# An SSM stage whose weights for each channel group are prepared in pieces between scan iterations, from two sets of buffers

**Trace summary.** One profiled execution on the slowest core, in us unless ns is written; L12 is line 12 of the kernel. 1 busy time (PEld: TensorE's weight loads), 2 busy tenths in 40 slices (PEclk: granted clock), 3 DMA queues, 4 the chain that ended last, 5 costly groups with the idle time before them and its releaser, 6 DMA issues.

```text
span 3050.0 us, 30372 instructions; the slowest of 8 cores (3010.6 to 3050.0 us)
## 1 busy us (share of the span) xinstructions
PE 1472.6 (48%) x8064; PEld 793.4 (26%) x8064; DVE 1292.7 (42%) x2780; ACT 786.3 (26%) x1979; POOL 446.7 (15%) x755
## 2 busy tenths in 40 slices
PE   1577124233142243245254445471557888782397
PEld 0233023123141241122131223220223333331143
DVE  2442354545645542644719265201333444441022
ACT  2222112212122122223332333441112443441011
POOL 0000013022031230222322222100000000000000
PEclk9988556556555556565575655555778998996699
DMA  6110100000000001666375456202333222222332
GB/s 140 63 51 33 26 14 1 11 4 1 14 1 0 1 1 15 186 131 171 111 142 198 75 179 138 43 1 56 96 97 37 25 25 28 26 24 50 55 106 95
DMA packets 98548, 188.35 MB, mean 62 GB/s; under 512 B 56950, under 2 KB 58134, under 8 KB 90170
## 3 DMA queue, kind: packets, MB, share of 16 engines
q0 software_dynamic: 70240, 124.79, 19.7%
q1 hardware_dynamic: 28140, 61.63, 7.2%
HBM read 218.70 MB, written 25.42 MB: 80 GB/s over the span
## 4 chain that ended last, share of the span: by engine, by line
PE 32%; DVE 25%; issue 16%; DMA 11%; ACT 9%; POOL 4%; DVEq 1%; ACTq 0%; POOLq 0%; SPq 0%
PE dpx L877 5%; PE fpa L826 5%; DVE s_prod L651 5%; PE fpg L829 4%; DMA s_vb<-cache_v,s_idx 3%; PE opx L770 3%; DMA wdb<-w_down 3%; PE py L413 2%; PE s_pso L691 2%; PE pq L1088 2%; PE psO L552 2%; PE psS L534 2%; DVEq L92 1%; DMA s_kt<-cache_k,s_idx 1%; ACT cbuf L837 1%
## 5 line engine op out<-in xcount | busy, mean ns | idle before, releaser
L413 PE MATMUL py<-hrb,wC 128*128 128x128 bf16 x256 | 101.2, 453 | 338.4 <-ACT hib L393 338.4
L552 PE MATMUL psO<-vA,eE 128*128 128x129 bf16 x1088 | 161.2, 289 | 182.3 <-POOL eE L549 161.5
L546 ACT ACTIVATE eE<-psS 128x512 bf16<-128x512 f32 (+1 forms) x320 | 167.1, 534 | 288.7 <-PE psS L534 274.3
L877 PE MATMUL dpx<-wdb,mT 128*128 128x512 bf16 (+1 forms) x748 | 165.3, 383 | 102.6 <-DMA wdb<-w_down 100.4
L829 PE MATMUL fpg<-hn2T,wgb 128*128 128x512 bf16 (+1 forms) x880 | 175.9, 339 | 75.5 <-DVE abuf L835 68.5
L826 PE MATMUL fpa<-hn2T,wab 128*128 128x512 bf16 (+1 forms) x880 | 202.4, 375 | 8.7 <-ACT cbuf L837 7.8
L651 DVE TENSOR_TENSOR s_prod<-s_kt,s_qbc 128x2048 f32<-128x2048 f32 x64 | 148.3, 2318 | 69.1 <-DMA s_kt<-cache_k,s_idx 69.1
L552 PEld LDWEIGHTS psO<-vA,eE 128*128 128x128 bf16 x1088 | 87.5, 121 | 287.6 <-issue 282.5
L534 PE MATMUL psS<-qT,kT 64*128 64x512 bf16 (+1 forms) x320 | 154.8, 503 | 3.7 <-DMA o_hims<-ost 3.7
L653 DVE TENSOR_REDUCE s_sc<-s_prod 128x32 f32<-128x2048 f32 x64 | 146.3, 2286 | 7.0 <-DVE s_prod L651 0.5
L413 PEld LDWEIGHTS py<-hrb,wC 128*128 128x128 bf16 x256 | 49.3, 193 | 354.0 <-issue 354.0
(11 more groups left out here) (283 smaller groups left out, 2822.4 us busy)
## 6 DMA issues: line engine op xcount, KB each, us to landing
xt<-xp SPq DMA_DIRECT2D x16, 512.0 KB, 4.4
oxt<-xp SPq DMA_DIRECT2D x16, 512.0 KB, 5.5
xscr<-oxt SPq DMA_DIRECT2D x16, 512.0 KB, 3.7
dxt<-xscr SPq DMA_DIRECT2D x16, 512.0 KB, 4.9
o_yp<-dxt SPq DMA_DIRECT2D x16, 512.0 KB, 3.0
wab<-w_up POOLq DMA_DIRECT2D x22, 256.0 KB, 4.4
wgb<-w_up POOLq DMA_DIRECT2D x22, 256.0 KB, 4.5
wdb<-w_down POOLq DMA_DIRECT2D x22, 256.0 KB, 3.6
```

Of the source, the lines that this page charges most:

```text
L413: S.op("pe", lambda e: e.matmul(o_ap, lhsT=wC[c][:, pl, r_ + 1, :], rhs=hX[j][:, :], start=(pl == 0 and r_ == 0 and c == 0), stop=False, s ...
L546: S.op("act", lambda e: e.activation(out=eE[j][:, qlo:512], in_=psS[j][:, qlo:512], func=AF.Exp), reads=[R_S[j]], writes=[R_E[j]])
L552: S.op("pe", lambda e: e.matmul(accO(qt), lhsT=eE[j][:, qt * 128:(qt + 1) * 128], rhs=vA[:, kb, h, :], start=(kb == 0 and qt in (0, 3)), s ...
L877: S.op("pe", lambda e: e.matmul(px[j][:n, hf, :], lhsT=mT[:, fc, c0:c0 + n], rhs=wdb[:, fc, hf * 512:(hf + 1) * 512], start=(fc == 0), sto ...
```

**Old kernel.**

- time, median of 3: 3042.31 us (3038.5 to 3043.61)
- the profiled execution: 3051.72 us, its span 3050.0 us
- spans of the 8 cores: 3010.6 to 3050.0 us
- granted TensorE clock, mean: 0.68 to 0.69 of full
- busy: PE, DVE, ACT, POOL: 48%, 42%, 26%, 15%
- state-space stage: about 316 to 1193 us

**Task.**

```python
dt = exp(log_dt); mag = exp(a_re * dt)
lb = mag * (cos(a_im * dt) + 1j * sin(a_im * dt))      # per group and state
bb = (lb - 1) / a * b                                  # (32 groups, 64 states, 16 channels)
h[t] = lb * h[t-1] + bb @ u[t]                         # complex scan over 2048 positions
y = Re(c @ h) + d * u
z = gelu(y); z = z * sigmoid(z @ w_glu)
# outputs also: the last h of the prompt, and h after one step for 4 decode rows a core
```

**Patch.** The buffers of `prep` are there twice, chosen by `q % 2`. `prep` is a generator: its complex products are on GpSimd in place of VectorE (the negated one as two operations), the sine tables have scratch tiles of their own, the raw `b` and `c` weights share one pair of tiles, so that `c` is loaded after the first product, and it yields after each half product, transpose group, `KK` matrix and table. `prep(0)` runs whole ahead of the loop; `prep(q + 1)` is advanced by three steps behind each iteration of channel group `q`, and what is left of it is run at the group's end. The state outputs are staged in tiles that `prep` used, behind a barrier, and stored by 10 DMAs in place of 4.

```diff
-            wB = [sb("wB%d" % c, [128, 4, 4, 128], BF16, pm) for c in range(2)]
-            wC = [sb("wC%d" % c, [128, 4, 5, 128], BF16, pm) for c in range(2)]
-            KK = sb("KK", [128, 4, 128], BF16, pm)
-            R_wB, R_wC, R_KK = Res("wB"), Res("wC"), Res("KK")
+            wB_ = [[sb("wB%d%d" % (qq, c), [128, 4, 4, 128], BF16, pm) for c in range(2)] for qq in range(2)]
+            wC_ = [[sb("wC%d%d" % (qq, c), [128, 4, 5, 128], BF16, pm) for c in range(2)] for qq in range(2)]
+            KK_ = [sb("KK%d" % qq, [128, 4, 128], BF16, pm) for qq in range(2)]
+            R_wB_ = [Res("wB%d" % qq) for qq in range(2)]
+            R_wC_ = [Res("wC%d" % qq) for qq in range(2)]
+            R_KK_ = [Res("KK%d" % qq) for qq in range(2)]
             braw = [sb("braw%d" % c, [128, 4, 128], F32, pm) for c in range(2)]
-            craw = [sb("craw%d" % c, [128, 4, 128], F32, pm) for c in range(2)]
+            craw = braw
...
-            etc = sb("etc", [128, 4, 128], F32, pm)
-            ets = sb("ets", [128, 4, 128], F32, pm)
-            R_et = [Res("et%d" % k) for k in range(4)]
+            etc_ = [sb("etc%d" % qq, [128, 4, 128], F32, pm) for qq in range(2)]
+            ets_ = [sb("ets%d" % qq, [128, 4, 128], F32, pm) for qq in range(2)]
+            R_et_ = [[Res("et%d%d" % (qq, k)) for k in range(4)] for qq in range(2)]
             eki = sb("e_ki", [128, 128], I32, pm)
+            esc = [sb("esc%d" % k, [128, 128], F32, pm) for k in range(5)]
+            R_esc = Res("esc")
...
             def prep(q):
                 qs = slice(4 * q, 4 * q + 4)
+                wB, wC, KK, R_wB, R_wC, R_KK = wB_[q % 2], wC_[q % 2], KK_[q % 2], R_wB_[q % 2], R_wC_[q % 2], R_KK_[q % 2]
+                etc, ets, R_et = etc_[q % 2], ets_[q % 2], R_et_[q % 2]
                 cb = lambda row: col[:, row, qs].unsqueeze(2).to_broadcast([128, 4, 128])
                 S.dma("sp", lambda e: e.dma_start(out=braw[0][:], in_=L["bcol_re"][:, qs, :]), "z_b", writes=[R_raw])
                 S.dma("sp", lambda e: e.dma_start(out=braw[1][:], in_=L["bcol_im"][:, qs, :]), "z_b", writes=[R_raw])
+
+                def cplx(o_re, o_im, R_o, x_re, x_im, R_x, rr_, ri_, neg_im=False):
+                    S.op("pool", lambda e: e.tensor_tensor(out=tq[0][:], in0=x_re, in1=cb(rr_), op=ALU.mult), reads=[R_x, R_col], writes=[R_tq])
+                    S.op("pool", lambda e: e.tensor_tensor(out=tq[1][:], in0=x_im, in1=cb(ri_), op=ALU.mult), reads=[R_x, R_col], writes=[R_tq])
+                    S.op("pool", lambda e: e.tensor_tensor(out=o_re, in0=tq[0][:], in1=tq[1][:], op=ALU.subtract), reads=[R_tq], writes=[R_o])
+                    yield
+                    S.op("pool", lambda e: e.tensor_tensor(out=tq[0][:], in0=x_im, in1=cb(rr_), op=ALU.mult), reads=[R_x, R_col, R_o], writes=[R_tq])
+                    S.op("pool", lambda e: e.tensor_tensor(out=tq[1][:], in0=x_re, in1=cb(ri_), op=ALU.mult), reads=[R_x, R_col, R_o], writes=[R_tq])
+                    if neg_im:
+                        S.op("pool", lambda e: e.tensor_tensor(out=tq[0][:], in0=tq[0][:], in1=tq[1][:], op=ALU.add), reads=[R_tq], writes=[R_tq])
+                        S.op("pool", lambda e: e.tensor_scalar(out=o_im, in0=tq[0][:], scalar1=-1.0, scalar2=None, op0=ALU.mult), reads=[R_tq], writes=[R_o])
+                    else:
+                        S.op("pool", lambda e: e.tensor_tensor(out=o_im, in0=tq[0][:], in1=tq[1][:], op=ALU.add), reads=[R_tq], writes=[R_o])
+                    yield
+                yield from cplx(bbf[0][:], bbf[1][:], R_bbf, braw[0][:], braw[1][:], R_raw, 13, 14)
                 S.dma("sp", lambda e: e.dma_start(out=craw[0][:], in_=L["cpad_re"][:, qs, :]), "z_b", writes=[R_raw])
                 S.dma("sp", lambda e: e.dma_start(out=craw[1][:], in_=L["cpad_im"][:, qs, :]), "z_b", writes=[R_raw])
-
-                def cplx(o_re, o_im, R_o, x_re, x_im, R_x, rr_, ri_, neg_im=False):
-                    S.op("dve", lambda e: e.tensor_tensor(out=tq[0][:], in0=x_re, in1=cb(rr_), op=ALU.mult), reads=[R_x, R_col], writes=[R_tq])
-                    S.op("dve", lambda e: e.tensor_tensor(out=tq[1][:], in0=x_im, in1=cb(ri_), op=ALU.mult), reads=[R_x, R_col], writes=[R_tq])
-                    S.op("dve", lambda e: e.tensor_tensor(out=o_re, in0=tq[0][:], in1=tq[1][:], op=ALU.subtract), reads=[R_tq], writes=[R_o])
-                    S.op("dve", lambda e: e.tensor_tensor(out=tq[0][:], in0=x_im, in1=cb(rr_), op=ALU.mult), reads=[R_x, R_col, R_o], writes=[R_tq])
-                    S.op("dve", lambda e: e.tensor_tensor(out=tq[1][:], in0=x_re, in1=cb(ri_), op=ALU.mult), reads=[R_x, R_col, R_o], writes=[R_tq])
-                    if neg_im:
-                        S.op("dve", lambda e: e.scalar_tensor_tensor(out=o_im, in0=tq[0][:], scalar=-1.0, in1=tq[1][:], op0=ALU.mult, op1=ALU.subtract),
-                             reads=[R_tq], writes=[R_o])
-                    else:
-                        S.op("dve", lambda e: e.tensor_tensor(out=o_im, in0=tq[0][:], in1=tq[1][:], op=ALU.add), reads=[R_tq], writes=[R_o])
-                cplx(bbf[0][:], bbf[1][:], R_bbf, braw[0][:], braw[1][:], R_raw, 13, 14)
                 S.op("act", lambda e: e.activation(out=pcb[0][0][:], in_=bbf[0][:], func=AF.Copy), reads=[R_bbf], writes=[R_pcb[0]])
                 S.op("act", lambda e: e.activation(out=pcb[0][1][:], in_=bbf[1][:], func=AF.Copy), reads=[R_bbf], writes=[R_pcb[0]])
                 for k in (1, 2, 3):
-                    cplx(pcb[k][0][:], pcb[k][1][:], R_pcb[k], bbf[0][:], bbf[1][:], R_bbf, *LBK[k])
+                    yield from cplx(pcb[k][0][:], pcb[k][1][:], R_pcb[k], bbf[0][:], bbf[1][:], R_bbf, *LBK[k])
...
                         S.op("act", lambda e: e.activation(out=wB[c][:, :, k, :], in_=ptb[:], func=AF.Copy), reads=[Rp], writes=[R_wB])
+                        yield
...
-                    cplx(wC[0][:, :, m, :], wC[1][:, :, m, :], R_wC, craw[0][:], craw[1][:], R_raw, *LBK[m], neg_im=True)
+                    yield from cplx(wC[0][:, :, m, :], wC[1][:, :, m, :], R_wC, craw[0][:], craw[1][:], R_raw, *LBK[m], neg_im=True)
...
                     S.op("act", lambda e: e.activation(out=KK[:, tau, :], in_=pkk[:, :], func=AF.Copy), reads=[Rpk], writes=[R_KK])
+                    yield
                 for pl in range(4):
                     pr_ = 4 * q + pl
-                    S.op("dve", lambda e: e.tensor_scalar(out=w_r[0][:], in0=tr1[:, 0:128], scalar1=col[:, 22, pr_:pr_ + 1],
-                                                          scalar2=None, op0=ALU.mult), reads=[R_tr1, R_col], writes=[R_w[0]])
-                    scr = dict(a=tt[0][:], ki=eki[:], kf=tt[1][:], m=tt[2][:], y=tt[3][:])
-                    sincos(S, "dve", ets[:, pl, :], etc[:, pl, :], w_r[0][:], scr, 128, R_et[pl], R_et[pl], R_tt, [R_w[0]], None)
+                    S.op("dve", lambda e: e.tensor_scalar(out=esc[4][:], in0=tr1[:, 0:128], scalar1=col[:, 22, pr_:pr_ + 1],
+                                                          scalar2=None, op0=ALU.mult), reads=[R_tr1, R_col], writes=[R_esc])
+                    scr = dict(a=esc[0][:], ki=eki[:], kf=esc[1][:], m=esc[2][:], y=esc[3][:])
+                    sincos(S, "dve", ets[:, pl, :], etc[:, pl, :], esc[4][:], scr, 128, R_et[pl], R_et[pl], R_esc, [R_esc], None)
+                    yield
...
-            prep(0)
+            for _ in prep(0):
+                pass
+            pg = prep(1)
             stA(0, *its[0])
             for n, itx in enumerate(its):
                 nxt = its[n + 1] if n + 1 < len(its) else None
@@ -442,8 +463,16 @@
                 stB(n, *itx)
                 stC(n, *itx)
                 stD(n, *itx)
+                if pg is not None:
+                    for _ in range(3):
+                        if next(pg, "end") == "end":
+                            pg = None
+                            break
                 if nxt is not None and nxt[0] != itx[0]:
-                    prep(nxt[0])
+                    if pg is not None:
+                        for _ in pg:
+                            pass
+                    pg = prep(nxt[0] + 1) if nxt[0] + 1 < 4 else None
                     stA(n + 1, *nxt)
...
+            S.barrier()
             pst = py[0]
-            ost = sb("ost", [16, 2 + 2 * NSC, 128], F32, pm)
+            _ot = (braw[0], braw[1], bbf[0])
+            oslot = lambda k: _ot[k // 4][0:16, k % 4, :]
             R_ost = Res("ost")
...
-                S.op("dve", lambda e: e.tensor_copy(out=ost[:, k, :], in_=pst[0:16, 0:128]), reads=[R_py[0]], writes=[R_ost])
-            S.dma("sp", lambda e: e.dma_start(out=L["o_hre"], in_=ost[:, 0, :]), "z_o", reads=[R_ost])
-            S.dma("sp", lambda e: e.dma_start(out=L["o_him"], in_=ost[:, 1, :]), "z_o", reads=[R_ost])
-            S.dma("sp", lambda e: e.dma_start(out=L["o_hres"].rearrange("s q m -> q s m"), in_=ost[:, 2:2 + NSC, :]), "z_o", reads=[R_ost])
```

(11 more changed lines are left out.)

**Forecast.** GpSimd was taken to become the limit in the iterations holding products. First prep +37, three hidden preps +39 and stores +3 sum to +79 us, discounted to +50: 3092 us, between 3015 and 3140.

**Outcome.** The edit cost 2.1% of the run time.

| | before | after |
|---|---|---|
| time, median | 3044.96 us (10 runs) | 3107.31 us (9 runs, 3102.04 to 3133.34) |
| ratio, 95% interval | 1 | 1.0213 (1.0186 to 1.0239) |
| span of the profiled execution | 3050.0 us | 3101.5 us |

What follows compares the result with a forecast made beforehand.

Steps and rivals of the forecast that it cites:

- three preps of 75 us: Borders between channel groups: the change takes three preps off the path, 3 x 75 = 225 us.
- The cost of a product on GpSimd: Complex products of prep: 1.2 to 1.7 us per 128x512 two-input operation, about 75 us a prep against 38 on VectorE.
- The first prep, which nothing covers: Ahead of the scan loop: the first prep stays exposed with its products on GpSimd, +37 us.
- a prep in pieces exposes more than it cost at the border: Scan iterations: each hidden prep exposes 88 us against 75 at the border, 3 x 13 = +39 us.
- The products on GpSimd: First eight iterations of a group: 75 us of GpSimd work hides only some 17, leaving 58 us exposed.
- The sine and cosine tables: Between scan iterations: tables land two to an iteration and wait on ScalarE, +20 us per hidden prep.
- Transposes and `KK`: Between scan matmuls on TensorE: they add +10 us per hidden prep.
- The output stores behind a barrier: State output stores: placed behind a new barrier, they cost +3 us.
- The step that failed: Whole sum: +79 us discounted to +50, since pieces of GpSimd, VectorE and TensorE excess should overlap one another.
- The strongest way to a faster kernel: Prep products: GpSimd does a 128x512 product in about 0.9 us, giving -41 us, 3001 us; chance of faster 0.27.

**Why the forecast of a slower kernel was right, and its size too small.**

The forecast was 3092 us, slower than before by 50; the kernel measured 3107 us, slower by 65. The main cause: the complex products were moved from VectorE to GpSimd, which does their operations in 1.04 to 1.49 us each where VectorE took 0.69. With only the products back on VectorE and all else of the change kept, the kernel took 3031 us in place of 3107, and 3043 before the change. The other half of the change, the preparation of a channel group's weights and tables (`prep`) in pieces between the scan iterations, gave almost nothing back: with the products on VectorE, a prep run whole at the group's border gave 3040 us and one run in pieces 3031, and the intervals of the two overlap (0.9932 to 1.0007 and 0.9949 to 1.0002 of before); by the trace a group takes 198.5 and 198.3 us.

Point by point:

- That three preps of 75 us leave the border between channel groups was right: the stretch from the last scan iteration to the next group's first fell from 100.5 to 25.6 us.
- The cost of a product on GpSimd was put at 1.2 to 1.7 us, 75 us a prep. In the first prep of the kernel after, 52 operations run from 349.8 to 423.3 us with one wait of 6.8 us in them: 67 us. A little over-sized, by 8 us.
- The first prep, which nothing covers, was put at +37 us. It measured +22.5: the engine cost 27.6 us (84.9 us with the products on VectorE, 112.4 to 112.6 on GpSimd), and 5 us came back because the first product waits for two loads in place of four. The prediction had left that gain out and over-sized the engine's cost by 9 us, so this term was 14.5 us too large.
- That a prep in pieces exposes more than it cost at the border, 88 against 75 us, because GpSimd has only 3 us free in an iteration, came out nearly to the us: 87 against 75, and a group grew by 12.3 us for 13 forecast. The terms inside it were less exact, and that they cancel is luck. The products on GpSimd were put at 58 us, 75 of work less 17 us of free time; the two stretches that hold them grew by 54 us (25 and 29), and about 4 of these are the transposes, so some 50 are left, which is what the measured 67 us of work less the same 17 gives. The sine and cosine tables were put at 20 us: with those of two groups left out the kernel took 56 us less, 28 a set. Transposes and `KK` were put at 10 us and took about 4 and 5.
- The output stores behind a barrier were put at +3 us. From the last GLU product to the first memset of attention it went from 12.5 to 16.2 us: +3.7.
- The step that failed is the last one. The sum of the terms was +79 us, and it was cut to +50 "since pieces of GpSimd, VectorE and TensorE excess should overlap one another". No row showed such an overlap, and none was found: the stretches of a group grew by 87 us for 88 forecast without any. Without the cut, and with the first prep at its measured size, the terms give 22.5 + 39 + 3 = +65, which is the result. The cut hid the over-sized first prep: the forecast with it was 15 us too low, and without it would have been 14 us too high.
- The strongest way to a faster kernel asked for a 128x512 operation of 0.9 us on GpSimd. It was 1.04 to 1.49 us.

How little free time is worth by itself is the better lesson. VectorE was busy for 12 of 28 us in a block of four iterations before the change, yet 75 us of prep put between the iterations took as long as at the border. Most of its free time is two waits, each in front of an operation that needs TensorE's last result. In VectorE's timeline of the kernel before:

```profile
440.90 0.29 DVE L356 TENSOR_TENSOR tt<-pbr,etc 128x128 f32<-128x128 f32 x1 [3.60 <-PE pbi L344]
...
457.11 0.75 DVE L429 SCALAR_TENSOR_TENSOR yf<-uT,dco,py 128x512 f32<-128x512 bf16 x1 [9.08 <-PE pbr L344]
```

The wait of 3.6 us in mid-block did take up products. The one of 9 us at the block's end stayed: every piece was issued behind the operation that waits there, and a piece behind it can't run in that wait. What the first wait hid, about 5 us, was lost to waits that the pieces brought with them. In the kernel with the products on VectorE it stood 9.1 us for copies in ScalarE's queue, and in the kernel with the products on GpSimd 11.4 us in the middle of a sine table, because the sine was queued on ScalarE behind the scan's casts, four matrix copies and a load of the function table. A slower pace, two steps an iteration in place of three, helped GpSimd (3077 us in place of 3107, which fits bursts of six operations that fill its pauses better than bursts of nine), and on VectorE it changed nothing (3035 and 3031 us). Whether pieces ahead of the long wait would hide more was not run.

**What to carry to other kernels.**

Before work is moved to an idle engine, multiply: here the idle engine took 1.5 to 2.2 times as long an operation, and the move cost 28 us in the one place where nothing covers it. Count an engine's free time not as a share but as waits in its queue, and ask of each piece whether it stands ahead of the operation that waits; here the pieces stood behind it, or waited for another engine's queue themselves, and in sum took their full length. When the terms of a sum are each read from a row, don't cut the sum for an overlap that no row shows.

**What the runs showed of the hardware.**

A VectorE operation that runs beside GpSimd's can be held for GpSimd's whole instruction. In the kernel with the products on GpSimd at the border, the four short iterations run beside them; VectorE and GpSimd rows of its timeline:

```profile
558.73 0.22 DVE L385 TENSOR_SCALAR tt<-h0r,col 128x4 f32<-128x4 f32 x1
559.05 1.26 POOL L309 TENSOR_TENSOR bbf<-tq 128x512 f32<-128x512 f32 x1
559.06 1.28 DVE L386 TENSOR_SCALAR tt<-h0i,col 128x4 f32<-128x4 f32 x1
560.45 1.07 DVE L387 TENSOR_SCALAR tt<-h0i,col 128x4 f32<-128x4 f32 x1
560.46 1.04 POOL L299 TENSOR_TENSOR tq<-bbf,col 128x512 f32<-128x512 f32 x1
```

An operation of four columns takes 0.22 us where it ends before GpSimd's next begins, and 1.28 and 1.07 us where GpSimd's of 1.26 and 1.04 us begins with it: it ends within 0.03 us of GpSimd's. The Trainium skill, page "SBUF — State Buffer", section "Who interferes with whom", says that the two engines share a pair of ports, that `tensor_scalar` is among the operations of VectorE that can enter the modes that take the pair, and that whoever comes second is then blocked for the whole instruction of the first; this trace agrees for these `TENSOR_SCALAR` rows. It is milder where VectorE's operation is a product of 512 columns beside GpSimd's of 128: with the products on VectorE and in pieces many took 0.75 to 0.76 us in place of 0.69. In the kernel after, the last sum of the rotation took 0.57 us on the mean (groups one to three) where it took 0.37 before, and in the first four iterations of a group VectorE was busy for 17.2 us with 32 operations, where 33 took 12.1. How much of the kernel's loss is this, and not GpSimd's longer operations themselves, no run separates; both come from the products on GpSimd. Where nine of GpSimd's operations stood between two iterations, the next iteration's first operation on GpSimd followed them without a gap, so it had waited for GpSimd and not for VectorE, and there this cost nothing.

Also not expected: GpSimd's product with a coefficient broadcast along the columns (1.04 us) is faster than its add of two full tiles (1.26 us), and its multiplication by a constant, with one input, is the slowest of the three (1.49 us). No run tells whether the operation or the form of its inputs makes the difference between the first two.
